# Order of the attention heads in the score and value matmuls of a fused two-layer decoder trunk

**Trace summary.** One profiled execution on the slowest core, in us unless ns is written; L12 is line 12 of the kernel. 1 busy time (PEld: TensorE's weight loads), 2 busy tenths in 40 slices (PEclk: granted clock), 3 DMA queues, 4 the chain that ended last, 5 costly groups with the idle time before them and its releaser, 6 DMA issues.

```text
span 1581.9 us, 24499 instructions
## 1 busy us (share of the span) xinstructions
PE 1532.3 (97%) x9222; PEld 1369.1 (87%) x9222; DVE 1125.0 (71%) x1005; ACT 913.9 (58%) x881; POOL 4.8 (0%) x11
## 2 busy tenths in 40 slices
PE   6999999899998999999799999999999999999996
PEld 6999999899998999998688888888888888888885
DVE  4566556544545655655697988989889898898985
ACT  5444334533435353343576867768677686776874
POOL 0000000000000000000000000000000000000000
PEclk9999999999999999999699999999999999999998
DMA  7435555455553445554698998989989899998980
GB/s 286 165 137 182 186 185 187 141 188 185 185 186 144 142 161 184 185 185 160 256 367 334 369 359 340 358 334 367 353 345 359 332 369 344 349 363 331 369 312 27
DMA packets 56443, 407.78 MB, mean 258 GB/s; under 512 B 6272, under 2 KB 6272, under 8 KB 7232
## 3 DMA queue, kind: packets, MB, share of 16 engines
q1 hardware_dynamic: 55440, 402.99, 68.6%
q0 software_dynamic: 656, 2.88, 0.5%
q10 hardware_dynamic: 288, 1.05, 0.2%
HBM read 405.84 MB, written 1.05 MB: 257 GB/s over the span
## 4 chain that ended last, share of the span: by engine, by line
PE 96%; DVE 2%; ACT 1%; issue 0%; DMA 0%; DVEq 0%; SPq 0%; ACTq 0%
PE bank L1127 94%; PE bank L1443 1%; PE bank L1158 1%; ACT merged L412 0%; PE bank L1200 0%; DMA xs<-x 0%; ACT merged L391 0%; DVE xs L683 0%; DVE w_lo L308 0%; ACT w_hi L300 0%; DVE stat L683 0%; DVE h_lo L683 0%; DVE route L683 0%; DVE stat L688 0%; ACT gate_buf L391 0%
## 5 line engine op out<-in xcount | busy, mean ns | idle before, releaser
L308 DVE TENSOR_TENSOR w_lo<-raw,w_hi 128x2048 fp32r<-128x2048 f32 (+1 forms) x407 | 873.4, 2160 | 231.0 <-ACT w_hi L300 230.8
L300 ACT ACTIVATE w_hi<-raw 128x2048 fp32r<-128x2048 f32 (+1 forms) x407 | 721.5, 1809 | 0.9 <-DMA raw<-stream 0.2
L1127 PE MATMUL bank<-h_hi,w_hi 128*128 128x256 f32 x1280 | 366.4, 286 | 0.9 <-DVE h_lo L691 0.9
L1127 PE MATMUL bank<-h_lo,w_hi 128*128 128x256 f32 x1280 | 364.3, 285 | 0.0
L1127 PE MATMUL bank<-h_hi,w_lo 128*128 128x256 f32 x1280 | 364.2, 285 | 0.0
L1127 PE MATMUL bank<-w_hi,pair_hi 128*128 128x512 f32 x792 | 318.8, 403 | 0.0
L1127 PE MATMUL bank<-w_hi,pair_lo 128*128 128x512 f32 x792 | 310.7, 392 | 0.0
L1127 PE MATMUL bank<-w_lo,pair_hi 128*128 128x512 f32 x792 | 309.9, 391 | 0.0
L1127 PEld LDWEIGHTS bank<-h_hi,w_hi 128*128 128x128 f32 x1280 | 247.9, 194 | 2.7 <-issue 2.0
L1127 PEld LDWEIGHTS bank<-h_lo,w_hi 128*128 128x128 f32 x1280 | 247.8, 194 | 0.5
L1127 PEld LDWEIGHTS bank<-h_hi,w_lo 128*128 128x128 f32 x1280 | 247.6, 193 | 0.0
(11 more groups left out here) (137 smaller groups left out, 1366.6 us busy)
## 6 DMA issues: line engine op xcount, KB each, us to landing
raw<-stream SPq DMA_DIRECT2D x383, 1024.0 KB, 4.8
weights_small<-layer_weights POOLq DMA_DIRECT2D x2, 768.0 KB, 7.1
xs<-x SPq DMA_DIRECT2D x1, 1024.0 KB, 5.5
weights_small<-gains POOLq DMA_DIRECT2D x2, 512.0 KB, 6.7
out<-merged ACTq DMA_DIRECT2D x2, 512.0 KB, 2.7
vec<-small SPq DMA_DIRECT2D x1, 300.0 KB, 2.9
weights_small<-tables POOLq DMA_DIRECT2D x1, 256.0 KB, 3.8
```

The source lines that it names most:

```text
L300: last = nc.scalar.activation(w_hi[:, start:start + cols.stop - cols.start], raw_of(s)[:, cols], ACT.Copy)
L308: last = nc.vector.tensor_tensor(lo_of(s)[:, cols], raw_of(s)[:, cols], w_hi[:, start:start + cols.stop - cols.start].bitcast(F32), ALU.su ...
L1127: return nc.tensor.matmul(dst, lhs_t, rhs, start=start, stop=stop)
```

**Starting point.**

- median of three runs: 1584.1 us (1581.2 to 1584.4)
- the profiled execution: one execution, span 1581.9 us
- TensorE matmuls busy: 1532.3 us, 97%
- TensorE weight loads busy: 1369.1 us, 87%
- VectorE busy: 1125.0 us, 71%
- ScalarE busy: 913.9 us, 58%
- mean DMA rate: 258 GB/s

**Reference program.**

```python
ATT_HEADS, ATT_KV_HEADS, HEAD_DIM, ATT_BLOCK, WINDOW = 8, 2, 64, 128, 128

def sliding_window_attention(q, k, v, sinks):
    ...
    qb = q.reshape(b, nb, ATT_BLOCK, ATT_KV_HEADS, grp, HEAD_DIM)
    kb, vb = band(k), band(v)          # the block before and the block itself
    scores = jnp.einsum('bnqkgd,bnskd->bnkgqs', qb, kb) * (HEAD_DIM ** -0.5)
    scores = jnp.where(valid[None, :, None, None], scores, NEG_INF)
    probs = jax.nn.softmax(jnp.concatenate([scores, sink_col], axis=-1), axis=-1)[..., :-1]
    out = jnp.einsum('bnkgqs,bnskd->bnqkgd', probs, vb)
    return out.reshape(b, s, ATT_WIDTH)
```

**Modification.** In the scores the loop variable n runs over 0 to 7 and the head is n // 2 + 4 * (n % 2), so the order is 0, 4, 1, 5, 2, 6, 3, 7 in place of 0 to 7. The values of the first block (part 0) take the same order. The values of the second block (parts 1 and 2) keep theirs.

```diff
-                    for h in range(HEADS):
+                    for n in range(HEADS):
+
+                        h = n // 2 + 4 * (n % 2)
                         half = slice(HD * (h // 4), HD * (h // 4) + HD)
                         last = mm(bank[4 + h // per][:, (h % per) * keys:(h % per + 1) * keys],
                                   q_t[half, h % 4, b * P:(b + 1) * P], k_t[half, 0:keys], True, True)
...
                     blocks = 1 if part == 0 else 2
-                    for h in range(HEADS) if part == 0 else range(4 * (part - 1), 4 * part):
-                        half = slice(HD * (h // 4), HD * (h // 4) + HD)
+                    for m in range(HEADS if part == 0 else 4):
                         for kb in range(blocks):
+
+                            h = m // 2 + 4 * (m % 2) if part == 0 else m + 4 * (part - 1)
+                            half = slice(HD * (h // 4), HD * (h // 4) + HD)
                             n = (h if part == 0 else (h % 4) * 2 + kb) * P
                             last = mm(bank[4][half, (h % 4) * P:(h % 4 + 1) * P], v_nat[:, kb, half],
                                       probs_t[:, n:n + P], kb == 0, kb == blocks - 1)
```

**After the run.** Change in run time: -0.33%.

With the change the kernel takes 1579.18 us (median of 8 runs, 1577.74 to 1580.5) against 1584.25 us before (8 runs, 1581.2 to 1586.93). The ratio is 0.9967, 95% interval 0.9957 to 0.9977: faster by 3.6 to 6.8 us. The profiled execution has a span of 1577.4 us, against 1581.9 before.

A forecast was written before the change was run, and what follows sets the result against it. TensorE was taken to bound the kernel where the change acts. Three reordered bursts saving 2.46 us per layer, 4.9 us for both, gave 1584.1 - 4.9 = 1579.2 us, between 1575.8 and 1583.0.

The forecast's parts named there:

- TensorE bounds the kernel there: Both layers' mixer stages: TensorE carries 96% of the chain that ended last, so time saved between projections should reach the end.
- Matmuls on different halves overlap: Score and block-0 value bursts: matmuls on different partition halves run together, banks permitting; complete overlap would halve 6.26 us per layer.
- The sum: Block-0 scores, block-0 values, block-1 scores: 1.71, 1.58, 2.97 us fall to 1.0, 1.0, 1.8; 4.9 us saved over both layers.
- The way to no gain: In the bursts: overlap only a single catch-up, loads keep about 0.1 us per matmul; 1584 us; chance within 0.2%: 0.27.

**Why the prediction was right, and which terms were mis-sized.**

The main cause of the faster kernel is that score matmuls which read different halves of the partitions (and value matmuls which write different halves) run at the same time on TensorE, and that TensorE sets the end. With every score matmul put on one half, all else as in the change, the score bursts took 2.05 and 3.72 us in place of 1.16 and 2.00, and the kernel 1585.84 us in place of 1579.18. The values were not changed alone; their burst went from 1.58 to 1.09 us.

- **TensorE bounds the kernel there, so its saved time reaches the end.** Right. The stretches of the chain with the bursts shrank by 4.0 us in the two layers together, and the stretch right behind them kept its 175.36 us in either layer. With each score burst run eight times over in the alternating order the median rose by 37.4 us, where the chain's stretches rose by 36.7.
- **Matmuls on different halves overlap; banks don't forbid it.** Right. The number of records in flight in the block-1 scores went from two, ahead of the old order's one switch of halves, to four in every window read. The forecast read that off a single switch in the old trace, where two became three or four for about 1 us. With every score matmul on one half and the banks still alternating, nothing was gained. By the Trainium skill, "TensorE: Matmul & The Clock Gate", section "Part 3: Packing small matmuls — row/col tiling", small matmuls that are addressed to tiles of the array run concurrently in it; the trace agrees, at 2.00 us for the block-1 scores against 3.72 with no overlap, 1.86 times as fast. In the section "Gotcha 1: PSUM Pressure" of "TensorEngine Tiling (Array Packing)" the Trainium skill warns that different row tiles cannot access one bank at once. Here the two groups' scores lie in different banks; scores of both groups in one bank were not tried. The values, which split by columns, overlapped inside one bank.
- **The sum: bursts of 1.0, 1.0 and 1.8 us, 2.46 us saved per layer, 4.9 in all.** The mis-sized terms. They measured 1.16, 1.09 and 2.00, so 2.01 us per layer and 4.0 in all. The end state was put too low: with all 16 block-1 score matmuls on one half the burst took 3.72 us, half of which is 1.86 and already more than the 1.8 forecast. The rest is the end of the burst, where the last records run out with none started behind them: at the steady pace of 0.108 us from start to start and 0.377 us for a single record, 15 x 0.108 + 0.377 = 2.0 us. That the predicted 1579.2 us met the measured 1579.18 is luck: about 1 us of the 5.1 between the medians is in no burst. It lies inside the interval of 3.6 to 6.8 us and is of the size of what stretches that the change does not touch vary by: the projections ahead of the first attention matmul took 25.43 us in one execution and 23.43 in another. Where it comes from was not settled.
- **The way to no gain: a catch-up at the switch, weight loads setting the pace at 0.1 us.** It did not happen. With each score burst run eight times over in the alternating order, a further block-0 burst cost 0.89 us, so a record takes 0.89 / 16 = 0.056 us, about half of the feared 0.1.

**What to carry to other kernels.**

Where matmuls use half of the array's rows or columns and TensorE bounds the stretch, order them so that neighbours use different halves; it cost no instruction here, and alternating took 2.00 us where a burst all on one half took 3.72. Heads in the order 0, 1, 4, 5, 2, 3, 6, 7, with a switch of halves every two heads (four records), gave 2.10 us where a switch every head gave 2.00 and none 3.72, so a coarser interleaving loses little. In these kernels the two halves' scores went to different banks; one bank for both was not tried. Look first for a switch that the old order already has: the count of records in flight around it tells whether the overlap works, and its gain has to come off the forecast.

**What the runs showed of the hardware beyond that.**

One switch of halves is worth about three records and not one: the block-1 scores take 3.72 us all on one half and 2.97 in head order, which has one switch, at 0.223 us a record, and the block-0 scores 2.05 and 1.71 us, at (2.05 - 0.272) / 15 = 0.119 us a record. In the trace of the kernel before, a record of 481 ns starts beside the fifth record of the block-1 scores. With all score matmuls on one half only the burst's first record is that long, and with the change the first two, one for each half. Taken for the second half's first, it shows TensorE starting the second half with three of the first half's eight records still to start.

Each half kept its own pace. In the block-1 scores the second record of a half starts 0.320 us after its first, the others 0.216 us apart, and the last lasts 0.377 us. That gives 0.320 + 14 x 0.216 + 0.377 = 3.72 us for 16 records on one half. With one switch it gives 0.974 + 0.320 + 6 x 0.216 + 0.377 = 2.97, the second half starting 0.974 us into the burst, and in alternation, where it starts 0.006 us into it, 2.00. All three are the measured lengths.

The weight loads were no limit in these bursts. Each load of a 64x128 tile is recorded with about 187 ns, in the old order and in the new, yet in steady alternation matmuls of block 0, each with a load of its own, went by at 0.056 us.
